# First weight loads split and reordered, one table column block on a second queue, and extra matmuls between two mean squares, in an eight-core hybrid decoder block

**Profile.** How to read it: one execution, slowest core, us unless ns; L and a number is a source line. 1 busy time by engine, 2 the same in 40 slices (tenths; PEclk the granted TensorE clock), 3 DMA queues, 4 the chain that set the end, 5 groups by cost and what they waited for, 6 DMA issues and landing times.

```text
span 173.1 us, 2999 instructions; the slowest of 8 cores (171.1 to 173.1 us)
## 1 busy us (share of the span) xinstructions
PE 159.5 (92%) x1164; PEld 151.2 (87%) x1164; DVE 117.6 (68%) x159; ACT 96.8 (56%) x176; POOL 25.8 (15%) x41
## 2 busy tenths in 40 slices
PE   7669999997999996999999999999999999999660
PEld 7569999997999996989999999989898999999430
DVE  0570169998327538995969778686959597887543
ACT  4240699985493969908364462819092745628430
POOL 4000688898600000000000000000000000000000
PEclk9966999999999999999999999999999999999996
DMA  5999999999999999999999999999999991000003
GB/s 172 180 366 282 350 328 348 335 346 326 348 333 344 341 335 354 326 333 352 324 310 331 335 335 329 320 343 339 360 333 337 356 321 54 4 0 0 0 0 121
DMA packets 7501, 47.40 MB, mean 274 GB/s; under 512 B 832, under 2 KB 1216, under 8 KB 2112
## 3 DMA queue, kind: packets, MB, share of 16 engines
q1 hardware_dynamic: 7488, 47.22, 82.0%
HBM read 46.69 MB, written 0.52 MB: 273 GB/s over the span
## 4 chain that ended last, share of the span: by engine, by line
PE 73%; ACT 12%; DVE 7%; DMA 5%; issue 1%; SPq 1%; DVEq 0%
PE bank L798 33%; PE bank L792 23%; ACT prod L417 9%; PE bank L741 7%; DMA ring<-units 5%; PE bank L697 4%; DVE conv L558 3%; PE bank L823 1%; DVE w_lo L587 1%; PE bank L852 1%; ACT prod L413 1%; PE bank L733 1%; PE bank L868 1%; ACT y L505 1%; DVE y L671 1%
## 5 line engine op out<-in xcount | busy, mean ns | idle before, releaser
L587 DVE TENSOR_TENSOR w_lo<-ring,w_hi 128x2048 fp32r<-128x2048 f32 x22 | 49.5, 2285 | 3.5 <-ACT w_hi L380 3.4
L380 ACT ACTIVATE w_hi<-ring 128x2048 fp32r<-128x2048 f32 x22 | 41.7, 1897 | 0.0
L792 PE MATMUL bank<-xg,ring 128*128 128x130 f32 x352 | 41.1, 275 | 0.0
L792 PEld LDWEIGHTS bank<-xg,ring 128*128 128x128 f32 x352 | 40.3, 191 | 0.1
L486 ACT ACTIVATE taps<-gate,par 128x128 f32<-128x128 f32 x22 | 9.7, 487 | 41.2 <-DVE gate L622 41.2
L798 PE MATMUL bank<-w_hi,x_hi 128*128 128x256 f32 x88 | 24.9, 283 | 1.3 <-DVE w_lo L587 1.3
L798 PE MATMUL bank<-w_hi,x_lo 128*128 128x256 f32 x88 | 24.6, 280 | 0.0
L798 PE MATMUL bank<-w_lo,x_hi 128*128 128x256 f32 x88 | 24.6, 279 | 0.0
L697 PE MATMUL bank<-xn,ring 128*128 128x160 f32 (+1 forms) x160 | 21.1, 294 | 0.0
L697 PEld LDWEIGHTS bank<-xn,ring 128*128 128x128 f32 x160 | 21.1, 190 | 0.0
L338 POOL TENSOR_TENSOR prod<-u,par 128x2080 f32<-128x2080 f32 (+1 forms) x8 | 16.2, 2042 | 18.7 <-DVE u L544 16.2
(11 more groups left out here) (89 smaller groups left out, 161.3 us busy)
## 6 DMA issues: line engine op xcount, KB each, us to landing
ring<-units SPq DMA_DIRECT2D x42, 1024.0 KB, 17.4
ring<-units SPq DMA_DIRECT2D x2, 512.0 KB, 8.6
x<-x_t SPq DMA_DIRECT2D x2, 320.0 KB, 3.4
fin_g<-final_g SPq DMA_DIRECT2D x1, 512.0 KB, 13.7
pw<-pool_w SPq DMA_DIRECT2D x1, 256.0 KB, 20.5
out<-y SPq DMA_DIRECT2D x1, 256.0 KB, 2.6
out<-y SPq DMA_DIRECT2D x2, 128.0 KB, 2.3
par<-table SPq DMA_DIRECT2D x1, 159.0 KB, 4.9
```

The lines of the kernel that those rows point to most:

```text
L380: nc.scalar.activation(w_hi[:, s % SPLIT, :], ring[:, n % RING, :], ACT.Copy).then_inc(unit_hi, 1)
L587: nc.vector.tensor_tensor(w_lo[:, s % SPLIT, :], ring[:, n % RING, :], w_hi[:, s % SPLIT, :].bitcast(F32), ALU.subtract).then_inc(value_lo ...
L792: mm = nc.tensor.matmul(pair_of(FGATE_BANK[i % 2], N1)[:, t, :], w[:, t, k, :], x1g[:, k, :], start=k == 0, stop=k == KT - 1)
```

**Timings so far.**

| quantity | value |
|---|---|
| median of three runs | 175.58 us (175.40 to 198.75) |
| time of the profiled execution | 175.22 us |
| its span on the slowest core | 173.1 us |
| spans of the eight cores | 171.1 to 173.1 us |
| mean granted TensorE clock of the cores | 0.968 to 0.987 |
| TensorE (PE) busy | 159.5 us, 92% |
| VectorE (DVE) busy | 117.6 us, 68% |
| ScalarE (ACT) busy | 96.8 us, 56% |
| GpSimd (POOL) busy | 25.8 us, 15% |
| the chain that ended last, by engine | PE 73%, ACT 12%, DVE 7%, DMA 5% |
| bytes by DMA | 47.40 MB, mean 274 GB/s |

**Task.**

```python
def _rmsnorm(x, g):
    return x * lax.rsqrt(jnp.mean(x * x, axis=-1, keepdims=True) + EPS) * g

def _conformer_conv_mixer(a_val, a_gate, conv_w, conv_b, ln_g, ln_b):
    h = a_val * jax.nn.sigmoid(a_gate)
    h = _causal_dwconv(h, conv_w, conv_b)          # 31 taps
    return jax.nn.silu(_layernorm(h, ln_g, ln_b))

# SEQ 1024, D_MODEL 1024, D_CONV 512, D_FF 2816, float32
h = _rmsnorm(x, norm_mix_g)
a_val, a_gate, b_in = jnp.split(h @ w_in, [D_CONV, 2 * D_CONV], axis=-1)
ya = _conformer_conv_mixer(a_val, a_gate, ...)
yb = _multiscale_pool_mixer(b_in, pool_w, pool_scale)
x = x + jnp.concatenate([ya, yb], axis=-1) @ w_out
h = _rmsnorm(x, norm_ffn_g)
gate, val = jnp.split(h @ w_up, 2, axis=-1)
gate = _causal_dwconv(gate, conv_f_w, conv_f_b)    # 3 taps
x = x + (jax.nn.silu(gate) * val) @ w_down
return _rmsnorm(x, norm_final_g)
```

**Modification.** After the two halves of x, the queue of SyncE now carries the gate columns of unit 0 in two halves of 256 KB, the value columns (512 KB), and then the table without g1. ScalarE issues the load of g1 (32 bytes per partition) on its own queue as its first instruction. VectorE's scaling of x waits for g1 alone, and the wait for the rest of the table comes after `xn`. On TensorE six more matmuls on the tile of ones stand between the second and the third matmul of the mean square, and the first gate projection waits for each half of its columns by itself.

```diff
--- before.py
+++ after.py
@@ -77,7 +77,7 @@
 
 ACT_TAPS = 14
 TAP_PAIRS = (TAPS + 1) // 2
-WARM_UP = 9
+WARM_UP = (9, 6)
 
 
 def hybrid_block(nc, x_t, table, pool_w, final_g, units, out):
@@ -168,7 +168,8 @@
         DOWN_BANK, FVALUE_BANK, TURNED_BANK, FGATE_BANK = (0, 1), (2, 3), (4, 5), (6, 7)
 
         x_loaded = [sem(f"x_loaded{h}") for h in range(2)]
-        first_gate_loaded = sem("first_gate_loaded")
+        first_gate_loaded = [sem(f"first_gate_loaded{h}") for h in range(2)]
+        g1_loaded = sem("g1_loaded")
         table_loaded = sem("table_loaded")
         pool_w_loaded = sem("pool_w_loaded")
         final_g_loaded = sem("final_g_loaded")
@@ -286,20 +287,18 @@
 
             for h in range(2):
                 sp.dma_start(x[:, halves(h), :], x_t[:, halves(h), :]).then_inc(x_loaded[h], 16)
-            sp.dma_start(par[:, :], table).then_inc(table_loaded, 16)
-            for n in range(UNITS):
+            for h in range(2):
+                sp.dma_start(ring[:, 0, h * D // 2:(h + 1) * D // 2],
+                             units[0, :, h * D // 2:(h + 1) * D // 2]).then_inc(first_gate_loaded[h], 16)
+            sp.dma_start(ring[:, 0, D:UNIT], units[0, :, D:UNIT]).then_inc(unit_loaded[0], 16)
+            sp.dma_start(par[:, KT:TABLE], table[:, KT:TABLE]).then_inc(table_loaded, 16)
+            for n in range(1, UNITS):
                 if n == U_OUT_B:
                     sp.dma_start(pw[:, :, :], pool_w).then_inc(pool_w_loaded, 16)
                 if n >= RING:
 
                     sp.wait_ge(*unit_read(n - RING))
-                first = 0
-                if n == 0:
-
-                    first = D
-                    sp.dma_start(ring[:, n, 0:first], units[n, :, 0:first]).then_inc(first_gate_loaded, 16)
-                sp.dma_start(ring[:, n % RING, first:UNIT],
-                             units[n, :, first:UNIT]).then_inc(unit_loaded[n % RING], 16)
+                sp.dma_start(ring[:, n % RING, :], units[n]).then_inc(unit_loaded[n % RING], 16)
             sp.dma_start(fin_g[:, :], final_g).then_inc(final_g_loaded, 16)
 
             for n, (first, last) in enumerate(PIECES):
@@ -380,6 +379,7 @@
                 nc.scalar.activation(w_hi[:, s % SPLIT, :], ring[:, n % RING, :], ACT.Copy).then_inc(unit_hi, 1)
 
 
+            act.dma_start(par[:, 0:KT], table[:, 0:KT]).then_inc(g1_loaded, 16)
             act.wait_ge(made, 1)
             load_functions(ACT.Sqrt)
             for h in range(2):
@@ -515,7 +515,7 @@
                 dve.wait_ge(x_squared, h + 1)
                 nc.vector.tensor_tensor(sq_sum[:, 2 * h:2 * h + 2, :], sq[:, 4 * h:4 * h + 2, :],
                                         sq[:, 4 * h + 2:4 * h + 4, :], ALU.add).then_inc(sq_added, 1)
-                dve.wait_ge(table_loaded, 16)
+                dve.wait_ge(g1_loaded, 16)
                 dve.wait_ge(x_loaded[h], 16)
                 nc.vector.tensor_tensor(xg[:, halves(h), :], x[:, halves(h), :],
                                         col("g1", h * half, half).unsqueeze(2).broadcast_to([P, half, NX]),
@@ -528,6 +528,7 @@
                 nc.vector.tensor_tensor(xn[:, halves(h), :], xg[:, halves(h), :],
                                         rstd1[:, :].unsqueeze(1).broadcast_to([P, half, NX]),
                                         ALU.mult).then_inc(xn_ready, 1)
+            dve.wait_ge(table_loaded, 16)
             dve.wait_ge(made, MADE)
             nc.vector.reciprocal(inv_count[:, :, 0:EDGE], col("counts", 0, CT * EDGE).rearrange(
                 "p (g e) -> p g e", g=CT)).then_inc(count_made, 1)
@@ -678,21 +679,27 @@
                 return ring[:, n % RING, :]
 
             pe.wait_ge(waking_made, 1)
-            for n in range(WARM_UP):
-                nc.tensor.matmul(bank[WARM_BANK][:, 0:P], waking[:, :], waking[:, :], start=True, stop=True)
-
+            def warm_up(times):
+                for n in range(times):
+                    nc.tensor.matmul(bank[WARM_BANK][:, 0:P], waking[:, :], waking[:, :], start=True, stop=True)
+
+            warm_up(WARM_UP[0])
 
             pe.wait_ge(made, 2)
             for k in range(half):
+                if k == 2:
+                    warm_up(WARM_UP[1])
                 pe.wait_ge(sq_added, k // 2 + 1)
                 mm = nc.tensor.matmul(bank[MS_BANK][:, 0:NX], mean_d[:, :], sq_sum[:, k, :], start=k == 0,
                                       stop=k == half - 1)
             mm.then_inc(ms_done, 1)
 
-            def columns(w, tile, into, tokens, ready, src):
+            def columns(w, tile, into, tokens, ready, src, landed=()):
 
                 cols = w.rearrange("p (a k n) -> p a k n", a=2, k=KT)[:, tile, :, :]
                 for k in range(KT):
+                    if landed and k % half == 0:
+                        pe.wait_ge(landed[k // half], 16)
                     pe.wait_ge(ready, k // half + 1)
                     mm = nc.tensor.matmul(into, cols[:, k, :], src[:, k, NX - tokens:NX], start=k == 0,
                                           stop=k == KT - 1)
@@ -702,14 +709,13 @@
                 w = ring[:, U_IN + j, :]
                 if j:
                     unit(U_IN + j)
-                else:
-                    pe.wait_ge(first_gate_loaded, 16)
                 if j >= 2:
 
                     pe.wait_ge(u_done, j - 1)
 
                 ready, src = (xn_ready, xn) if j else (x_scaled, xg)
-                columns(w, 0, bank[GATE_BANK[j % 2]][:, 0:NX], NX, ready, src).then_inc(gate_proj, 1)
+                columns(w, 0, bank[GATE_BANK[j % 2]][:, 0:NX], NX, ready, src,
+                        () if j else first_gate_loaded).then_inc(gate_proj, 1)
                 unit(U_IN + j)
                 columns(w, 1, bank[VALUE_BANK[j % 2]][:, 0:NX], NX, ready, src).then_inc(value_proj, 1)
```

**Effect.** The edit saved 1.2% of the run time.

The changed kernel takes 173.62 us (median), the kernel before 175.50 us on the same chip: ratio 0.988, 95% interval 0.984 to 0.993. That is 1.9 us where 4.8 were forecast. The profiled execution took 172.97 us; its spans are 169.6 to 170.9 us. In the executions of the experiments further down the clock of some pairs of cores, or of all eight, was held at 0.81 from about 14 us or later, so they are read from the stretch ahead of that and from the cores that kept their clock.

The account below looks back on a forecast made before the run. The prediction took the kernel to be bound by the landing of the first gate columns and the chain behind it to the last conv sum; 2.1 us (start) plus 3.2 (clock), 5.3, less 0.5 gave 170.8 us, range 169.6 to 173.4.

Parts of the forecast that it names:

- the clock term: First projections (tile 0): with the clock held, their 32 instructions take 4.4 us instead of 7.61, 3.2 us gained.
- the start term: Start of the first projections (tile 0): at 8.2 us instead of 10.31, 2.1 us gained.
- the rival: TensorE runs dry before unit 1, the clock falls, tile 1 projects at half pace: about 177 us; chance of slower 0.03.
- the weight stream should not take it back: Weight loads: the stream ends some 25 us before the kernel's end, so it should take back none of the gain.

**Why the prediction was wrong.**

The change was forecast to make the kernel faster by 4.8 us, to 170.8; it did make it faster, by 1.9 us, to 173.6, outside the range of 169.6 to 173.4.

**The main cause of what was measured.** The gain is the TensorE clock. Before, it fell between 7.6 and 9.8 us by core and came back between 13.0 and 16.5, and the 32 instructions of the first projections took 7.61 us on the slowest core; after, they run at full pace. With the six extra matmuls alone, loads untouched, they took 4.61 us, and the first projected tile came at 15.25 us on the latest core, against 17.95 before and 15.20 with the whole change. Nearly all of the gain at that point is that. The new loads alone kept the clock up on six cores of eight, and on the other two the tile came at 15.7. On the way to the end about 0.5 us (mean over cores; 0.9 on the slowest) is given back, as ScalarE waits for unit 11 of the weights before it splits it into a high and a low part: from the last conv sum to the end it took 130.8 us before, 131.3 with the change, and 130.8 again (four cores) when the split read another unit, already landed.

**Right: the clock term.** The prediction priced a held clock at 3.2 us, by the full pace of 139 ns an instruction. Measured, from 7.61 us on the slowest core before to 4.61 with the extra matmuls alone, it was 3.0; at the tile's end 2.7 on the latest core, 2.3 in the mean, since two cores had lost the clock for half as long. The Trainium skill, "TensorE: Matmul & The Clock Gate", Part 1, says that the engine's default is the half clock and that activity releases it; the trace agrees: the first 18 instructions on the tile of ones took 234 ns each and twelve later ones of the same shape 125, and idle time stands ahead of each fall.

**Wrong: the start term, 2.1 us.** The prediction took the gate halves, sent straight behind x, to be there by 8 us, the mean square to be done at 7.8, and the projections to start at 8.2. The second half landed at 10.39 us in the mean, the whole gate before at 10.26, and the mean square was done at 9.0, before at 9.1. The table, put down as what was in the way, was not: with it moved behind, a core still drew only 92 to 194 GB/s between 4.5 and 9 us (means of eight), as before (113 to 236). The first packets of the weights are slow, 186 to 579 ns in the mean for 2 KB, where packets of x, 2.5 KB, take about 130; with the gate sent ahead of x they were slow too (232 to 264 between 3 and 7.5 us), and x was not. The trace before showed the low rate, before and behind the landing of the table at 6.53 us. Core 7 in two stretches (the last number is GB/s; from 9 to 10 us it is 377):

```profile
6.00:7.00 1.00, 0.55 (x3) 0.31 (x2) 0.45 (x1) 0.00 (x0) 0.00 (x0) 1.00 1.00 180
7.00:8.00 1.00, 0.16 (x1) 0.17 (x2) 1.00 (x3) 0.00 (x0) 0.00 (x0) 1.00 0.85 221
```

All the changes to the loads together moved the first tile by about 0.6 us in the mean, 0.05 on the latest core. At that tile it is the largest miss of the sum; what it would have been worth at the end stands below, with the rival.

**Wrong: "the weight stream should not take it back".** The prediction looked at the end of the stream, over some 25 us before the end of the kernel. What counts is each unit at the time of its first use. Unit 11 landed at 46.0 to 47.6 us and was wanted at 48.4 to 50.3: a slack of 1.1 to 3.9 us by core, 2.6 in the mean, where 4.8 us were to be gained. The change moved the first use forward by 2.6 us and the landing back by 1.0 (47.93 against 46.95 in the mean; unit 1 already by 0.9). The wait was 0.3 to 1.5 us, 1.0 in the mean, and behind it stand, in the order of ScalarE and VectorE, all of the work on x1, the tokens after the first residual sum. Half of it was absorbed: before, TensorE was what came last there, and the split had room. The stream did not catch up, though unit 11 was issued some 3 us sooner: it moves 303 to 349 GB/s from 9 us on. The Trainium skill, "HBM Reference", Specifications (TRN2), gives about 358 GB/s for each core when both of a pair stream; the slices of the page after, 303 to 349, agree, and two of the page before, 360 and 366, lie a little above.

**The rival was real, in a milder form.** The prediction named TensorE running dry before unit 1, and the clock falling there, as the way to a slower kernel. With the change it waited up to 1.4 us for unit 1 and the clock held. With weights for tile 0 there from the start, so that the projections began at 8.1 to 8.8 us as forecast, it waited up to 2.4 us, and on one core of eight the clock fell and the last conv sum ended 1.1 us later than with the change on its latest core. So the missing 2.1 us would have been worth next to nothing to the kernel: core spans averaged 170.4 us, against 170.5 with the change, and the longest was 171.8, against 171.9. Where the mean clock stayed at 0.991 or more (six of fourteen) they averaged 169.2, so an earlier start does reach the end when the clock is kept.

**A cost left out.** The prediction let the extra matmuls hold the mean square to 7.8 us. They stand in front of its second half and can run at half pace: on core 0 the clock rose only at 10.32 us, on the other seven between 4.0 and 6.8. There the six took 2.77 us, elsewhere 1.50 to 1.66, and the mean square ended at 10.8 us, on the other seven at 8.2 to 9.1. It was the latest core at the first projected tile for that (15.20 us). So the squares came 0.8 us sooner in the mean, and the mean square didn't. The timeline of core 0 after the change:

```profile
7.33 2.77 PE L684 MATMUL bank<-waking 128*128 128x128 f32 x12
...
9.89 0.92 PE L693 MATMUL bank<-sq_sum,mean_d 128*128 128x160 f32 x4
...
10.65 4.51 PE L704 MATMUL bank<-xg,ring 128*128 128x160 f32 x32
```

Open: why the first packets of the weights are slow, and how much of the 0.9 us by which unit 1 is later comes from smaller pieces and how much from the order. On another chip, with the gate in one piece, unit 1 landed at 14.34 us, with halves at 14.5, and with the old loads at 14.01, so 0.3 of those 0.5 us came without the smaller pieces.

**What to carry to other kernels.**

Before a gain at the head of a streamed kernel is passed on to the end, list for each unit when it lands and when it is first wanted, and take the smallest slack; the end of the stream says nothing. A wait then costs what the chain behind it doesn't absorb, here half of it. A load that is moved up the queue lands earlier only if what stood ahead of it held it up, so read the rate in the stretch first. Idle time ahead of the first matmuls was paid twice here, once as waiting and once as half clock, and it is the worst of the cores that sets the price.

**What the runs showed of the hardware.**

The profile prints a granted clock of 1.00 for the first microseconds, but no record stands behind it. In the trace of the changed kernel the first record of the clock, at 1.00, begins at 5.14 us on core 1 and at 10.32 on core 0. Ahead of it matmuls run at half pace: on core 1 the 18 instructions on the tile of ones at 1.05 us took 4.21 us, 234 ns each, and the twelve of the same shape at 6.88, behind the first record, took 1.50, 125 ns each. On core 0 the same twelve at 7.33, still ahead of it, took 2.77, 231 ns each. So at the head of a kernel the pace is read from durations, or from where the first record begins.

How long TensorE may wait differs from core to core. With the new loads and without the extra matmuls, 2.33 us of waiting ahead of the projections left the clock of core 4 at 1.00, while core 2 lost it with 1.67; both had been idle before that as well.
